# A transformer block on one core: four of the 24 second weight halves of an expert are made by POOL instead of DVE

### Which function is being tuned?

```python
def _swiglu(t, w_gate_up, w_down):
    gu = t @ w_gate_up
    f = w_down.shape[0]
    return (jax.nn.silu(gu[..., :f]) * gu[..., f:]) @ w_down

def _moe(t, router_w, router_b, w_gate_up, w_down):
    logits = t @ router_w + router_b
    top_v, top_i = lax.top_k(logits, 2)
    gates = jax.nn.softmax(top_v, axis=-1)
    combine = jnp.sum(jax.nn.one_hot(top_i, 8) * gates[..., None], axis=-2)
    y = jnp.zeros_like(t)
    for e in range(8):
        y = y + combine[:, e:e + 1] * _swiglu(t, w_gate_up[e], w_down[e])
    return y
```

### Which lines change?

POOL runs a loop over the eight experts and makes the second half of items 7, 11, 15 and 19, counting on a semaphore `w_lo_pool`. DVE leaves these four out. SyncE and TensorE wait for the semaphore of the engine that made the item.

```diff
 M_AHEAD = 3
+M_POOL = (7, 11, 15, 19)
+M_DVE = MI - len(M_POOL)
...
+        def m_lo_done(e, s):
+
+            if s in M_POOL:
+                return mo["w_lo_pool"], e * len(M_POOL) + (M_POOL.index(s) + 1)
+            return mo["w_lo"], e * M_DVE + (M_SLOTS + s + 1 - sum(q < s for q in M_POOL))
...
             with sp.Fori(0, NEXP) as e:
                 for s, item in enumerate(M_ITEMS):
                     slot, size = s % M_SLOTS, moe_size(item)
-                    sp.wait_ge(mo["w_lo"], e * MI + (s + 1))
+                    sp.wait_ge(*(m_lo_done(e, s - M_SLOTS) if s >= M_SLOTS else (mo["w_lo"], e * M_DVE + (s + 1))))
                     load(m_raw[:, slot, 0:size], moe_w[e, :, M_OFFSETS[s]:M_OFFSETS[s] + size], m_full[slot])
...
+            with pool.Fori(0, NEXP) as e:
+                for s in M_POOL:
+                    slot, cut = s % M_SLOTS, moe_size(M_ITEMS[s])
+                    pool.wait_ge(mo["w_hi"], e * MI + (s + 1))
+                    pool.tensor_tensor(m_lo[:, slot, 0:cut], m_raw[:, slot, 0:cut], m_hi[:, slot, 0:cut].bitcast(f32),
+                                       ALU.subtract).then_inc(mo["w_lo_pool"], 1)
...
-                    if s + M_AHEAD < MI or not last:
+                    if s + M_AHEAD not in M_POOL and (s + M_AHEAD < MI or not last):
                         m_low(e, s + M_AHEAD)
...
-                    pe.wait_ge(mo["w_lo"], e * MI + (M_SLOTS + s + 1))
+                    pe.wait_ge(*m_lo_done(e, s))
```

More of the change, by code:

```diff
@@ L378, in build @@
         s_gx = sem("gate_exp")
-        mo = {s: sem(f"moe_{s}") for s in ("rank", "tok_turned", "tok", "fits", "pick", "put_turned", "put",
+        mo = {s: sem(f"moe_{s}") for s in ("rank", "tok_turned", "tok", "fits", "w_lo_pool", "pick", "put_turned", "put",
                                            "weighed", "slot_w", "gathered", "xg", "w_hi", "w_lo", "pe", "silu",
```

### Where does the old version spend its time?

The page is one execution under the profiler, slowest core; times in us unless marked ns, Lnnn a source line. Parts: engine busy times, 40 slices in busy tenths (PEclk is TensorE's granted clock), DMA queues, the critical chain, the costliest instruction groups (busy, mean ns, idle before and its releaser), DMA issues.

```text
span 1524.7 us, 21733 instructions
## 1 busy us (share of the span) xinstructions
PE 1377.8 (90%) x8011; PEld 1129.0 (74%) x8012; DVE 785.3 (52%) x1135; ACT 682.4 (45%) x1008; POOL 172.7 (11%) x145
## 2 busy tenths in 40 slices
PE   5979898797999999999888867889999999999887
PEld 2756666475888888888664435888998998898886
DVE  1555555245233343333634433347887887886443
ACT  3355656424121122122444433447676676666332
POOL 0012223101312213031012220000000000000000
PEclk9989999898999999999898887679999999999998
DMA  9314434642332342313124335139888889888340
GB/s 366 139 44 141 157 128 139 194 111 56 102 92 80 89 125 80 105 58 101 56 81 141 111 111 189 74 127 314 308 313 320 315 305 317 315 309 307 113 152 30
DMA packets 119669, 251.99 MB, mean 165 GB/s; under 512 B 7968, under 2 KB 81952, under 8 KB 118560
## 3 DMA queue, kind: packets, MB, share of 16 engines
q1 hardware_dynamic: 119584, 250.81, 48.4%
HBM read 249.74 MB, written 1.05 MB: 164 GB/s over the span
## 4 chain that ended last, share of the span: by engine, by line
PE 76%; DVE 10%; DMA 6%; issue 4%; ACT 4%; SPq 0%; POOL 0%; ACTq 0%; DVEq 0%; POOLq 0%
PE bank L1572 72%; DMA m_raw<-in_moe 4%; DVE m_lo L1428 3%; ACT m_hi L968 1%; PE bank L1711 1%; DMA first_w<-in_ada 1%; DVE nmax L1159 1%; PE bank L1929 1%; DVE sq L1101 1%; DVE mraw L1356 1%; DMA raw<-in_mla_w_dkv 1%; DMA ada_raw<-in_ada 1%; PE bank L2003 1%; DVE h_lo L1094 1%; PE bank L2072 0%
## 5 line engine op out<-in xcount | busy, mean ns | idle before, releaser
L1428 DVE TENSOR_TENSOR m_lo<-m_raw,m_hi 128x1536 fp32r<-128x1536 f32 (+1 forms) x192 | 309.8, 1620 | 112.2 <-ACT m_hi L968 110.9
L968 ACT CAST m_hi<-m_raw 128x1536 fp32r<-128x1536 f32 (+1 forms) x192 | 263.3, 1374 | 148.1 <-DMA m_raw<-in_moe 83.1
L1572 PE MATMUL bank<-h_hi,w_hi 128*128 128x512 f32 (+1 forms) x544 | 214.0, 393 | 11.7 <-DVE h_lo L1094 11.7
L1572 PE MATMUL bank<-h_lo,w_hi 128*128 128x512 f32 (+1 forms) x544 | 210.7, 387 | 0.0
L1572 PE MATMUL bank<-h_hi,w_lo 128*128 128x512 f32 (+2 forms) x544 | 205.6, 385 | 0.0
L1572 PE MATMUL bank<-m_hi,xg_hi 128*128 128x384 f32 (+1 forms) x448 | 149.3, 333 | 2.5 <-issue 2.3
L1572 PE MATMUL bank<-m_lo,xg_hi 128*128 128x384 f32 (+1 forms) x448 | 146.5, 327 | 0.0
L1572 PE MATMUL bank<-m_hi,xg_lo 128*128 128x384 f32 (+1 forms) x448 | 146.3, 326 | 0.0
L1075 DVE TENSOR_TENSOR w_lo<-raw,w_hi 128x2048 fp32r<-128x2048 f32 (+4 forms) x49 | 112.5, 2302 | 52.8 <-ACT w_hi L845 33.4
L1572 PEld LDWEIGHTS bank<-h_hi,w_hi 128*128 128x128 f32 x544 | 103.8, 191 | 40.4 <-issue 13.8
L1572 PEld LDWEIGHTS bank<-h_lo,w_hi 128*128 128x128 f32 x544 | 103.8, 191 | 22.3 <-issue 0.8
(11 more groups left out here) (256 smaller groups left out, 2623.6 us busy)
## 6 DMA issues: line engine op xcount, KB each, us to landing
m_raw<-in_moe SPq DMA_DIRECT2D x144, 768.0 KB, 5.7
ada_raw<-in_ada SPq DMA_DIRECT2D x80, 512.0 KB, 4.6
m_raw<-in_moe SPq DMA_DIRECT2D x48, 512.0 KB, 3.6
raw<-in_ffn_w_gate_up SPq DMA_DIRECT2D x44, 512.0 KB, 4.9
first_w<-in_ada SPq DMA_DIRECT2D x8, 1024.0 KB, 16.2
mw_raw<-in_mla SPq DMA_DIRECT2D x8, 640.0 KB, 6.4
raw<-in_ffn_w_down SPq DMA_DIRECT2D x8, 576.0 KB, 4.6
raw<-in_ffn_w_down SPq DMA_DIRECT2D x12, 384.0 KB, 3.4
```

The lines of the kernel that those rows point to most:

```text
L968: act.copy(m_hi[:, slot, 0:size], m_raw[:, slot, 0:size]).then_inc(mo["w_hi"], 1)
L1428: dve.tensor_tensor(m_lo[:, slot, 0:cut], m_raw[:, slot, 0:cut], m_hi[:, slot, 0:cut].bitcast(f32), ALU.subtract).then_inc(mo["w_lo"], 1)
L1572: return pe.matmul(out_, lhs, rhs, start=start, stop=stop, skip_group_check=True)
```

### How fast was the old version?

| | value |
|---|---|
| time, median of 3 runs | 1529.94 us |
| the profiled execution's own time | 1526.51 us |
| its span in the trace | 1524.7 us |
| granted TensorE clock over the span | 0.938 |
| PE busy | 1377.8 us (90%) |
| PE weight loads busy | 1129.0 us (74%) |
| DVE busy | 785.3 us (52%) |
| ACT busy | 682.4 us (45%) |
| POOL busy | 172.7 us (11%) |
| read from HBM | 249.74 MB |
| matmuls with `m_hi` and `xg_hi` (narrow path) | x448, 7 experts of 64 |

### Faster or slower?

The changed kernel takes 1543.93 us (median of 16 runs, 1536.44 to 1550.57) against 1529.97 us before (16 runs). The ratio is 1.01, 95% interval 1.0082 to 1.0117: 14 us, or 0.9%, slower by the medians. The profiled execution took 1538.57 us, with a span of 1536.8 us; its granted TensorE clock over the span was 0.940, against 0.938 before, so the clock is not the cause.

A forecast was written before the change was run, and what follows sets the result against it. It took TensorE to bound the expert stage, with almost no slack in the slot loop; 1.5 us extra in four rounds of seven experts gave 42 us, less 4 for item 15, so 1568 us, range 1538 to 1620.

The forecast's parts named there:

- TensorE bounds the stage, the slot loop has little slack behind it: Narrow experts: TensorE busy 52.8 of 54 us is the limit; the slot loop fills 8.7 of a 9 us round.
- Relieving DVE buys little: Narrow experts: taking four subtractions, some 6.5 us per expert, off DVE gains little, as DVE is not the limit.
- strongest rival: DVE, relieved of 6.5 us an expert, works earlier, POOL fits in gaps, second-half waits vanish: 1520 us; no separate chance given.
- POOL needs 3.9 us for 1536 columns, from 1.29 us for 512: POOL's subtraction of two SBUF tiles: an estimated 3.9 us for 1536 columns, against DVE's 1.6.
- The two engines exclude each other: POOL's subtraction waits for a running DVE subtraction, then holds up DVE's for item 8, 12 or 16.
- the sum for a round of slot 3: Slot 3's load, cast, wait, POOL subtraction and hand-overs: 10.6 against 9.1 us, an extra 1.5 us a round.
- The wait of 0.9 us for a running DVE subtraction: Slot 3's round: after the cast, POOL waits 0.9 us for DVE before its subtraction starts.
- The four extras: Four slot 3 rounds in each of seven experts, 1.5 us extra apiece, give 42 us, less 4 for item 15.
- Loads 12 to 14 wait behind load 11: Loads are issued in order, so loads 12 to 14 also wait behind load 11, which waits for POOL's item 7.
- All four in slot 3 matters: POOL's items 7, 11, 15 and 19 all lie in slot 3, so that slot's rounds take the extra 1.5 us.
- The wide expert pays nothing: The one wide expert, bound by TensorE, loses no time from the change.

### Why the direction was right and the size nearly three times too large

**The cause.** The change was forecast to cost 38 us. It costs 15 by its ratio (1.0099, the middle of its interval), 14 by the medians. The main cause is the length of POOL's subtraction, 3.58 us for 1536 columns where DVE takes 1.75: with POOL subtracting only half of the columns (1.86 us; the rest of the correction left out) and all else as in the change, the kernel took 1525.56 us, ratio 0.9965 (0.994 to 0.9989), and the loss was gone. The length costs in two ways, and a gain stands against them. Each term is the difference of two ratios to the kernel before, so the three add up to the 15 us by construction:

| term | from | share | us |
|---|---|---|---|
| DVE relieved of four subtractions an expert | POOL only writes zeros to the four items, 1.4 us each: 0.9961 | -0.39% | -6 |
| items wait longer for POOL | POOL writes zeros for 3.56 us an item instead of 1.4: 1.0053 less 0.9961 | +0.92% | +14 |
| POOL's reads hold up DVE | the change less the 3.56 us of zeros: 1.0099 less 1.0053 | +0.46% | +7 |

By the intervals of the runs the terms are good to about 2, 4 and 5 us, so each is clear of zero. That the wait for POOL (14) costs more than the hold-up of DVE (7) is likely but not shown: their difference of 7 us is good to about 8. Nor are the two independent. With the zeros, which leave DVE undisturbed, 25 loads stood behind a load that waited for POOL, up to 2.2 us; in the change none did.

**TensorE bounds the stage, the slot loop has little slack behind it: held in part.** TensorE is busy 97% of the narrow experts' stretch before. But it waited 12.8 of 340 us for second halves there, and the chain that ended last ran through loads, casts and subtractions for more than a quarter of the time; relieving DVE made the kernel faster. And "little" was not "none": with DVE making all 24 and the word on four items passed on about 1.1 us late, the kernel took 1534.65 us, ratio 1.0012 (0.9982 to 1.0041), 2 us and by the interval at most 6.

**Relieving DVE buys little: missed.** The sum of the prediction put it at nothing, since DVE was busy 46 of 54 us. DVE ends last in several of TensorE's waits all the same, and with POOL only writing zeros to the four items in 1.4 us the kernel took 1522.91 us, 6 us less than before. Busy 85% in program order, with other work between the subtractions, is not idle when it is needed. The prediction's strongest rival, a relieved DVE for 1520 us, had this mechanism right; POOL's length outweighed it.

**POOL needs 3.9 us for 1536 columns, from 1.29 us for 512: nearly held.** It took 3.58 on the mean, twice DVE's 1.75. The Trainium skill, GPSIMD Engine Reference, section 3.1, gives 1.96 for an fp32 `tensor_tensor` add of 2048 columns (4497 against 2293 ns), and the trace agrees with 2.0 (median 3.51 over 1.75).

**The two engines exclude each other: held, and measured.** POOL subtracting unrelated tiles beside the untouched kernel took it to 1573.88 us, ratio 1.027, with one of DVE's subtractions at 4.91 us. DVE's instruction with a PSUM operand kept its 0.61 us beside POOL, and the one with two SBUF operands ended 1.6 us after POOL did. POOL's memset, 1.11 us for 1216 columns, left DVE's longest at 1.761 us. The Trainium skill, SBUF — State Buffer, section "Who interferes with whom", has a DVE instruction with two SBUF inputs contend with a POOL instruction that reads SBUF, and not with one that only writes it. The same page of the Trainium skill, section "SBUF: two separate sides", has whichever starts first keep the ports for the whole instruction while the other blocks. The traces agree with all of it. In the change the hold-up costs only 7 us, as there was less of it: DVE's subtractions took some 23 us longer in all, beside the unrelated tiles 60. Most of it fell on items 8 and 12, and there it was nearly made up for: DVE came to them earlier, with item 7 or 11 no longer ahead of them, and they were ready only 0.2 and 0.3 us later after their casts than before.

**The step that failed is the sum for a round of slot 3, "load about 4 us, cast 1.5, wait for DVE 0.9, POOL 3.9, hand-overs 0.3, together 10.6 against 9.1", an extra 1.5 us in each of 28 rounds.** Read from the traces between the loads of the slot (mean of items 7, 11, 15 and 19 of the second to sixth expert, us):

| term | predicted | before | after |
|---|---|---|---|
| load, issue to landing | 4 | 5.1 | 4.7 |
| wait for ACT | none | 0.3 | 0.2 |
| cast | 1.5 | 1.4 | 1.4 |
| wait for the subtracting engine | 0.9 | 0.6 | 0.1 |
| subtraction | 3.9 | 1.6 | 3.3 |
| hand-over | 0.3 | 0.2 | 0.2 |
| round | 10.6 (before: 9.1) | 9.1 | 9.9 |

The extra was 0.8 us a round instead of 1.5. Three things were off:

- The wait of 0.9 us for a running DVE subtraction was hardly there: POOL started 0.08 us after the cast, and its fastest and mean lengths for 1536 columns lie close (3.45 and 3.58). Before, DVE had come to items 7, 11 and 19 late, 0.7, 1.1 and 0.4 us after the cast, as they stood behind other work. So the four items were ready only 1.2 us later on the mean.
- POOL's 3.9 us stood for all four rounds, with 4 us taken off in all for item 15. The mean was 3.3 (3.58, and 2.4 for item 15). The load, at 4.7 instead of 4, took some of this back.
- The four extras were added up with nothing set against them. The other two rounds of the slot gave 0.9 us an expert back, which left 2.5 us an expert: those behind the first took 57.9 us instead of 55.3.

**Loads 12 to 14 wait behind load 11: not so in the change.** Each load was issued 0.16 to 0.18 us after the item four before it was made. DVE, held up by POOL and in order, didn't make items 8 to 10 before POOL had made item 7. With the 3.56 us of zeros, where DVE isn't held up, 25 loads did wait so. **All four in slot 3 matters: not so.** With items 4, 9, 14 and 19, one in each slot, the kernel took 1544.97 us, ratio 1.0092 (1.006 to 1.0124), the same loss, good to some 6 us.

**The wide expert pays nothing: held.** Its first load was issued 14.6 us later than before and its last second half was made 12.0 us later. The loss was complete when it began.

**What stays open.** Whether the cost of a late item is in proportion. With all work left on DVE, a delay of 0.9 us cost 2 us (at most 6); with DVE relieved, zeros of 3.56 instead of 1.4 us made the items 2.0 us later and cost 14 (good to 4). A steep rise past a microsecond would fit, and so, at the edges of the intervals, would a plain proportion. No run tells these apart, nor how the cost divides between the wait for POOL and the hold-up of DVE beyond the sizes above.

### What carries over to other kernels?

Price a moved step by two delays: how much later each item is ready (longer step less the wait that it had behind other work on its old engine), and how much the old engine is held up by the new one. Where the two engines contend, ask for how long the old engine is held up in all: POOL subtracting unrelated tiles, with DVE's work unchanged, cost 12 us with DVE held up for 24 us, and 42 us with 60. Set against both what the old engine's relief gives back, here 6 us. POOL at about the length of DVE's step (768 columns, 1.86 us) gained 0.35%, so here what could be moved to it was bounded by the length of its step, not by its idle time.

### What did the hardware show that was not expected?

- A POOL memset of 1216 columns of float32 took 1.11 us and held up none of DVE's subtractions of two SBUF tiles (longest 1.76 us in 192, and in 160 beside memsets of up to 1.39 us). POOL's subtraction of two SBUF tiles holds them up until it ends.
- The hold-up is nearly the whole remaining length of the other's instruction: DVE's 1.75 us became 4.91 when it started 0.19 us behind a POOL subtraction of 3.48.
- POOL subtracting unrelated tiles, with nobody waiting for it, cost 42 us though it was at it for only 124 of 1578 us: it held DVE's subtractions up for some 60 us.
